# Rotating the query and key heads before their norm factor, and scaling softmax rows on ScalarE, in an eight-core encoder block

## The chip, the cores and the metric

One Trainium2 chip, all 8 cores. Each core runs the same program on its own 64 query tokens of 512; there is no traffic between cores. The metric is the device time in microseconds of the slowest core. Engine names below are those of the profile: PE (TensorE), PEld (its weight loads), DVE (VectorE), ACT (ScalarE), POOL (GpSimd), SP (SyncE).

## The reference

The part around the change is the attention mixer; before it stands a feed-forward half step, behind it an output projection, a cross-attention and a second feed-forward half step.

```python
def rmsnorm(x, g):
    y = xf * lax.rsqrt(jnp.mean(xf * xf, axis=-1, keepdims=True) + RMS_EPS)
    return (y * g)
def _rotate(x, cos, sin):
    x1, x2 = x[..., :F], x[..., F:]
    return jnp.concatenate([x1 * c - x2 * s, x2 * c + x1 * s], axis=-1)
def gqa_axial_attention(q, k, v, q_gain, k_gain, tables):
    q = rmsnorm(q.reshape(B, S, N_KV_HEADS, GQA_GROUP, HEAD_DIM), q_gain)
    k = rmsnorm(k.reshape(B, S, N_KV_HEADS, HEAD_DIM), k_gain)
    q = apply_axial_rope(q, tables)
    k = apply_axial_rope(k, tables)
    def attend(qblk):
        s = jnp.einsum('bqkgd,bskd->bkgqs', qblk, k) * scale
        p = jax.nn.softmax(s, axis=-1)
        return jnp.einsum('bkgqs,bskd->bqkgd', p, v)
```

The sizes: 512 tokens, model width 1024, 16 query heads and 4 key/value heads of 64, feed-forward width 2816, 256 memory tokens. The norm factor of a head is one number for each token and head, so it commutes with the rotation, which mixes features of one head.

## The kernel before, in words

**Layout.** Activations stand transposed, features on partitions. Every core computes the first feed-forward, the keys, the values and the position transform over all 512 tokens, and everything from the queries on for its own 64. Each engine has its own program, written by hand in the order in which it runs; they meet only at semaphores.

**The weight stream.** All weights come in 105 chunks of up to 1 MB that SyncE loads strictly in order (`load`, L398). A chunk goes into a buffer of its own list (`places`): it waits for the chunk that was in the buffer before (`BEFORE`), or, at a buffer's first use, for the event in `SLOT_FREE`. SyncE waits in order, so one load that waits holds all behind it.

```python
V_USED = ("chunk_used", FIRST["v"] + 1)
SLOT_FREE = dict(zip(range(RING, len(raw)), (
    ("chunk_used", FIRST["k"]), ("chunk_used", HI_LAST[2] + 1), ("chunk_used", HI_LAST[3] + 1),
    V_USED, V_USED, V_USED, V_USED, V_USED, ("zt_full", 2), ("q_lo", 2),
```

Chunk 43 is v. Chunk 52 goes into its buffer, and chunks 53 to 57 wait for `V_USED`; chunk 58 waits for the second half of the position products (`zt_full`), 59 for `q_lo`. Chunks up to v are split by ACT (`hi_through`, a rounded high part) and DVE (`lo_through`, L777, the rest) and multiplied in three products (L352 to L354).

**The stage of the change.** After the first feed-forward PE computes k, and then in this order: features of h turned (L1296), q0, norm factors turned, head statistic 0 of the keys (`head_stat(0)`, L1322), q1, two token tiles of v with the q tiles turned between them (`combine`, L1285), head statistic 1 of the queries (`head_stat(1)`), the other two token tiles of v, positions(0) (L1373), the first two scores (L1415, L1416), positions(1), the softmax rows turned (L1422), and so on.

```python
by_token(FIRST["v"], ps_a, S["v_full"], 1)
pe.wait_ge(S["head_neg_half"], 1)
head_stat(1)
half_by_token("v", 1, S["v_full"])
```

**Heads.** `kq` holds the keys (first two columns of 512) and the core's queries (the third). ACT squares them (`head_squares`, L563), PE sums squares by head, ACT forms the inverse root (`head_root`, L569 to L575). DVE ends the factor and applies it with the gain (`head_norm`, L905, L909), swaps the halves of 16 by a shuffle (L912), multiplies by cosine and sine and adds (`rotate`). `roped` counts it. ACT then writes the rounded high parts (`k_high`, `q_high`), DVE the rests (`k_low`, `q_low_part`). The scores wait for `q_lo`.

**Softmax.** For each of eight head groups DVE takes row maxima (L987), ACT the exponentials with their sums (L639), DVE the reciprocal (L992) and the scaled rows (`scale_probs`, L994). PE turns them (`turn_probs`).

Of the kernel before, what the change touches and what calls it, by code (L numbers as in the profile page):

```python
# [158 lines left out]
def encoder_block(nc, xT, memT, stream, gains, head_gains, rope, channel_dft, position_dft, identity,  # L159
                  outT):  # L160
    with ExitStack() as ctx:
        base = -(-nc.sbuf_base // 32) * 32

        def at(name, shape, kib, dt=F32):
            return nc.alloc_sbuf_tensor_at(name, shape, dt, offset=base + int(kib * KIB))
# [45 lines left out]
        rope_cos = at("rope_cos", [P, TOKENS], F + 12)  # L211
        rope_sin = at("rope_sin", [P, TOKENS], F + 14)
# [66 lines left out]
        def turned_bank(u):  # L279
# [23 lines left out]
            "head_factor", "normed", "shuffled", "rope_mul", "roped", "q_gain_scaled",  # L303
# [33 lines left out]
        def wide(ap, n=2):  # L337
            return ap.unsqueeze(1).to_broadcast([P, n, ap.shape[1]])
# [131 lines left out]
        def _(act):  # L470
# [55 lines left out]
            for half in range(2):  # L526
                for j in HALF_PAIRS[half]:
                    c = FIRST[f"gate_up1_{j}"]
                    hi_through(c + 2)
                    act.wait_ge(S["gate_out"], j + 1)  # L530
                    nc.scalar.activation(silu_t[:, :, :], gate_t[:, :, :], ACT.Silu).then_inc(S["silu"], 1)
                    hi_through(c + 3)
                    act.wait_ge(S["product"], j + 1)
                    two = slice(2 * (j - HALF_PAIRS[half][0]), 2 * (j - HALF_PAIRS[half][0]) + 2)
                    copy(ff_hi[:, two, :], up_t[:, :, :]).then_inc(S["ff_hi"], 1)
                for p in range(DOWN_PAIRS):
                    hi_through(FIRST[f"down1_{half}_{p}"] + 3)
                    if half == 1:
                        if p == DOWN_PAIRS - 1:
                            hi_through(FIRST["k"] + 2)  # L540
                        for d in (2 * p, 2 * p + 1):
                            high(d, G_MIX, (S["h_new"], D_TILES + d + 1))
                            square(d, 1, (S["h_new"], D_TILES + d + 1))


            act.wait_ge(S["chunk_used"], FIRST["k"])
            act.dma_start(rope_cos[:, :], rope[0]).then_inc(S["rope_loaded"], 16)
            act.dma_start(rope_sin[:, :], rope[1]).then_inc(S["rope_loaded"], 16)
# [58 lines left out]
            head_squares(1)  # L607
            act.wait_ge(S["token_factor_out"], 1)
            v_out(0)
            v_out(1)  # L610
            head_root(1)
            act.wait_ge(S["h_own_kept"], 1)

# [27 lines left out]

# [29 lines left out]
            exponentials(3)  # L671
            o_rows(0)
# [3 lines left out]
            exponentials(5)  # L676
            o_rows(1)
# [3 lines left out]
            exponentials(7)  # L681
            o_rows(2)
# [90 lines left out]
        def _(dve):  # L773
# [77 lines left out]
            for half in range(2):  # L851
                for j in HALF_PAIRS[half]:
# [12 lines left out]
                    if j == 1:  # L865
                        dve.wait_ge(S["consts_loaded"], 32)
                        nc.vector.tensor_scalar(head_gain[:, 2:3], head_gain[:, 1:2], SCALE, None, ALU.mult)\
                            .then_inc(S["q_gain_scaled"], 1)
                    dve.wait_ge(S["ff_hi"], j + 1)
# [27 lines left out]
            def head_norm(s, between=None):  # L897
                c = head_cols(s)
                g = head_gain[:, 0:1] if s == 0 else head_gain[:, 2:3]
# [8 lines left out]
                dve.wait_ge(S["q_gain_scaled"], 1)  # L908
                nc.vector.scalar_tensor_tensor(head_a[:, c, :], kq[:, c, :], g, head_b[:, c, :],  # L909
                                               ALU.mult, ALU.mult).then_inc(S["normed"], 1)  # L910
                dve.wait_ge(S["normed"], s + 1)
                nc.vector.stream_shuffle(head_c[:, c, :], head_a[:, c, :], [(i + 16) % 32 for i in range(32)])\  # L912
                    .then_inc(S["shuffled"], 1)

            def rotate(s):

                if s == 0:
                    view = lambda t: t[:, 0:2, :]
                    sin, cos = wide(rope_sin[:, :]), wide(rope_cos[:, :])
                else:  # L920
                    view = lambda t: t[:, 2, :].rearrange("p (d t) -> p d t", t=OWN)
                    sin, cos = wide(rope_sin[:, 0:OWN], D_TILES), wide(rope_cos[:, 0:OWN], D_TILES)
                dve.wait_ge(S["rope_loaded"], 32)
                tt(view(head_b), view(head_a), cos, ALU.mult).then_inc(S["rope_mul"], 1)
                dve.wait_ge(S["shuffled"], s + 1)
                tt(view(head_c), view(head_c), sin, ALU.mult).then_inc(S["rope_mul"], 1)
                dve.wait_ge(S["rope_mul"], 2 * s + 2)
                tt(view(kq), view(head_c), view(head_b), ALU.add).then_inc(S["roped"], 1)
# [21 lines left out]
            tt(kq[:, 0:2, :], ps_a[:, :, :], rf, ALU.mult).then_inc(S["k_out"], 1)  # L950
            dve.wait_ge(S["rf_turned"], 1)
# [29 lines left out]
            k_low(kq[:, 0:2, :], k_both, S["k_hi"], S["k_lo"])  # L981
            q_low_part(q_of, q_lo, q_hi, S["q_hi"], S["q_lo"])
# [7 lines left out]
            def scale_probs(t):  # L990
# [17 lines left out]
            scale_probs(0)  # L1008
            scale_probs(1)
# [4 lines left out]
            scale_probs(2)  # L1014
            scale_probs(3)
# [5 lines left out]
            scale_probs(4)  # L1021
            scale_probs(5)
# [3 lines left out]
            scale_probs(6)  # L1026
            scale_probs(7)
# [648 lines left out]
```

## Time and profile before

| what | us |
|---|---|
| median of 5 runs | 606.69 |
| the 5 runs | 607.55, 585.26, 606.69, 607.10, 605.22 |
| the profiled execution | 585.66 |
| its span on the slowest core (core 1) | 583.8 |
| spans of the 8 cores | 579.2 to 583.8 |
| PE busy in the span | 557.9 (96%) |
| DVE busy | 237.4 (41%) |
| ACT busy | 169.2 (29%) |
| POOL busy | 19.6 (3%) |

Times in the views are microseconds from the start of the span. Matmuls are pipelined, so a busy PE isn't PE at its peak, and a row's duration can overlap the next. A releaser in brackets is what ended an engine's idle time by the profile. The slices of the page are 1/40 of the span each, 14.6 us.

### The profile page before, as it was taken

Reading aid. Unit: us, or ns where it says so; the run is one execution under the profiler, and the core shown is the slowest. Engines: PE = TensorE matmul, PEld = TensorE weight load, DVE = VectorE, ACT = ScalarE, POOL = GpSimd, SP = SyncE. Lnnn points to the kernel's source line nnn. Section 1 sums busy time; section 2 is a strip of 40 time slices with the busy share of each in tenths; the row PEclk is TensorE's granted clock in tenths of the full one; section 3 lists DMA queues with packets and bytes.
Section 4 is the critical chain, followed back from the end, with each engine's and each line's share of the span. In section 5 each row is a group of like instructions: output and inputs, shape, how many; then the busy total and the mean of one; then the engine's idle time right before and its main releaser. Section 6 shows DMA issues by size and latency. Waiting matters only on the chain.

```text
span 583.8 us, 7173 instructions; the slowest of 8 cores (579.2 to 583.8 us)
## 1 busy us (share of the span) xinstructions
PE 557.9 (96%) x3097; PEld 437.6 (75%) x3097; DVE 237.4 (41%) x285; ACT 169.2 (29%) x213; POOL 19.6 (3%) x29
## 2 busy tenths in 40 slices
PE   3999999999999999999999999999799899799995
PEld 2888888888888888888888888868775567676663
DVE  2676533433423324434434554566834332211101
ACT  3664311311412202312312531354623312310010
POOL 0000000000000000000000000100007210000000
PEclk9999999999999999999999999999799999999999
DMA  7971311212233232322112233597799999999993
GB/s 187 284 281 73 144 73 58 106 54 63 100 127 142 98 120 84 132 73 78 58 45 85 96 145 144 176 319 262 213 334 315 316 339 343 347 344 342 300 314 115
DMA packets 18030, 105.53 MB, mean 181 GB/s; under 512 B 2256, under 2 KB 2768, under 8 KB 7760
## 3 DMA queue, kind: packets, MB, share of 16 engines
q1 hardware_dynamic: 17424, 104.41, 53.6%
q10 hardware_dynamic: 576, 0.68, 0.4%
q8 instruction: 24, 0.39, 0.3%
q14 instruction: 6, 0.05, 0.0%
HBM read 104.82 MB, written 0.26 MB: 180 GB/s over the span
## 4 chain that ended last, share of the span: by engine, by line
PE 88%; DMA 6%; DVE 4%; ACT 1%; issue 0%; SPq 0%; DVEq 0%
PE ps_b L1263 13%; PE ps_a L352 7%; PE ps_a L353 7%; PE ps_a L354 7%; PE ps_b L352 6%; PE ps_b L353 6%; PE ps_b L354 6%; DMA raw<-stream 5%; PE ps_c L353 4%; PE ps_d L353 4%; PE ps_c L354 4%; PE ps_c L352 4%; PE ps_d L354 4%; PE ps_d L352 4%; PE ps_a L1496 1%; PE ps_a L1485 1%
## 5 line engine op out<-in xcount | busy, mean ns | idle before, releaser
L777 DVE TENSOR_TENSOR w_lo<-raw,w_hi 128x2048 fp32r<-128x2048 f32 (+3 forms) x46 | 81.2, 1775 | 18.8 <-ACT w_hi L486 18.8
L486 ACT ACTIVATE w_hi<-raw 128x2048 fp32r<-128x2048 f32 (+3 forms) x46 | 68.5, 1497 | 55.1 <-PE ps_d L354 24.5
L352 PE MATMUL ps_a<-x_hi,w_hi 128*128 128x512 f32 x176 | 69.5, 395 | 9.6 <-DVE x_lo L794 9.6
L354 PE MATMUL ps_a<-x_hi,w_lo 128*128 128x512 f32 x176 | 69.0, 392 | 0.0
L353 PE MATMUL ps_a<-x_lo,w_hi 128*128 128x512 f32 x176 | 69.0, 392 | 0.0
L352 PE MATMUL ps_b<-x_hi,w_hi 128*128 128x512 f32 x160 | 62.7, 392 | 0.0
L353 PE MATMUL ps_b<-x_lo,w_hi 128*128 128x512 f32 x160 | 62.6, 391 | 0.0
L354 PE MATMUL ps_b<-x_hi,w_lo 128*128 128x512 f32 x160 | 62.5, 391 | 0.0
L1263 PE MATMUL ps_b<-raw,scaled 128*64 128x256 f32 (+1 forms) x448 | 50.3, 375 | 0.0
L352 PEld LDWEIGHTS ps_a<-x_hi,w_hi 128*128 128x128 f32 x176 | 33.3, 189 | 16.7 <-issue 9.8
L1263 PEld LDWEIGHTS ps_b<-raw,scaled 128*64 128x64 f32 x448 | 32.3, 137 | 13.5 <-issue 1.9
L777 DVE TENSOR_TENSOR up_t<-ps_b,row_factor 128x1024 f32<-128x1024 f32 x10 | 12.2, 1224 | 68.4 <-PE ps_b L354 68.4
L353 PEld LDWEIGHTS ps_a<-x_lo,w_hi 128*128 128x128 f32 x176 | 33.3, 189 | 7.1 <-issue 0.2
L354 PEld LDWEIGHTS ps_a<-x_hi,w_lo 128*128 128x128 f32 x176 | 33.3, 189 | 7.0
L486 ACT ACTIVATE ff_hi<-up_t 128x1024 fp32r<-128x1024 f32 x11 | 11.7, 1064 | 91.8 <-DVE up_t L777 91.8
L352 PEld LDWEIGHTS ps_b<-x_hi,w_hi 128*128 128x128 f32 x160 | 30.3, 189 | 6.4
L354 PEld LDWEIGHTS ps_b<-x_hi,w_lo 128*128 128x128 f32 x160 | 30.3, 189 | 6.3
L353 PEld LDWEIGHTS ps_b<-x_lo,w_hi 128*128 128x128 f32 x160 | 30.3, 189 | 6.3
L352 PE MATMUL ps_c<-ff_hi,w_hi 128*128 128x512 f32 x88 | 34.2, 389 | 0.0
L353 PE MATMUL ps_c<-ff_lo,w_hi 128*128 128x512 f32 x88 | 34.2, 389 | 0.0
L354 PE MATMUL ps_c<-ff_hi,w_lo 128*128 128x512 f32 x88 | 34.2, 389 | 0.0
L352 PE MATMUL ps_d<-ff_hi,w_hi 128*128 128x512 f32 x88 | 34.2, 389 | 0.0
(205 smaller groups left out, 760.6 us busy)
## 6 DMA issues: line engine op xcount, KB each, us to landing
raw<-stream SPq DMA_DIRECT2D x79, 1024.0 KB, 15.0
raw<-stream SPq DMA_DIRECT2D x8, 768.0 KB, 5.0
raw<-stream SPq DMA_DIRECT2D x8, 640.0 KB, 4.7
raw<-stream SPq DMA_DIRECT2D x8, 512.0 KB, 24.3
raw<-stream SPq DMA_DIRECT2D x8, 256.0 KB, 11.2
h<-xT SPq DMA_DIRECT2D x4, 512.0 KB, 11.6
mem<-memT SPq DMA_DIRECT2D x1, 1024.0 KB, 14.8
dft<-position_dft SPq DMA_DIRECT2D x1, 256.0 KB, 17.9
```

The costliest lines, as they stand in the source:

```text
L352: nc.tensor.matmul(out, a[0], b[0], start=start, stop=False)
L353: nc.tensor.matmul(out, a[0], b[1], start=False, stop=False)
L354: return nc.tensor.matmul(out, a[1], b[0], start=False, stop=stop)
L486: return nc.scalar.activation(out, in_, ACT.Copy, scale=scale)
L777: return nc.vector.tensor_tensor(out, a, b, op)
L1263: last = nc.tensor.matmul(unit_bank(u)[rows, :], stack[:, k, :], raw[SLOT[c]][:, first:first + cols], start=k == 0, stop=k == k_tiles - 1)
L1485: last = nc.tensor.matmul(ps_a[:, 0, m * MEM_LEN:(m + 1) * MEM_LEN], raw[SLOT[c]][:, k * P:(k + 1) * P], mem[:, k, :], start=k == 0, stop= ...
L1496: last = nc.tensor.matmul(ps_a[:, 1, m * COLS:(m + 1) * COLS], mem[:, k, rows], raw[SLOT[c]][:, k * COLS:(k + 1) * COLS], start=k == 0, st ...
```

## The change

1. Rotation works on the raw projections. `start_rotation(s)` shuffles `kq` into a tile of its own (`partner`) and multiplies it by a shuffled gain and the sine; `finish_rotation(s)` multiplies `kq` by gain and cosine and adds. `head_scale(s)` ends the norm factor and multiplies it in last. For the keys, the start stands right behind `k_out`, the finish behind the scaling of the position table, and both ahead of the low part of v. For the queries, the start stands behind the keys' `head_scale`, the finish behind `k_low`.
2. ACT does `k_high` ahead of the queries' square, and `q_high` ahead of v's last two tiles.
3. The rotation tables are loaded at the start of the first feed-forward's second half, and lie at another place.
4. The multiplication of the softmax rows moves from DVE to ACT, behind the exponentials of each pair.

PE's, POOL's and SP's programs stay as they are.

```diff
@@ ACT, first feed-forward
             for half in range(2):
+                if half == 1:
+                    act.wait_ge(S["chunk_used"], FIRST[f"gate_up1_{HALF_PAIRS[1][0]}"])
+                    act.dma_start(rope_cos[:, :], rope[0]).then_inc(S["rope_loaded"], 16)
+                    act.dma_start(rope_sin[:, :], rope[1]).then_inc(S["rope_loaded"], 16)
...
-            act.wait_ge(S["chunk_used"], FIRST["k"])
-            act.dma_start(rope_cos[:, :], rope[0]).then_inc(S["rope_loaded"], 16)
-            act.dma_start(rope_sin[:, :], rope[1]).then_inc(S["rope_loaded"], 16)
@@ ACT, heads
             unit_out(U["q1"])
-            head_squares(1)
-            act.wait_ge(S["token_factor_out"], 1)
-            v_out(0)
-            v_out(1)
-            head_root(1)
-            act.wait_ge(S["h_own_kept"], 1)
...
+            act.wait_ge(S["h_own_kept"], 1)
+            act.wait_ge(S["token_factor_out"], 1)
             k_high(kq[:, 0:2, :], k_both, (S["roped"], 1), S["k_hi"])
+            head_squares(1)
+            v_out(0)
+            v_out(1)
+            head_root(1)
+            q_high(q_source, q_hi, (S["roped"], 2), S["q_hi"])
             v_out(2)
             v_out(3)
-            q_high(q_source, q_hi, (S["roped"], 2), S["q_hi"])
@@ ACT, softmax, and so for each pair
+            def scale_probs(t):
+                act.wait_ge(S["row_inv"], t + 1)
+                copy(probs[t % 2][:, :], probs[t % 2][:, :], row_inv[:, t:t + 1]).then_inc(S["probs_scaled"], 1)
...
             exponentials(1)
+            scale_probs(0)
+            scale_probs(1)
             turned_even(0)
@@ DVE, second pair of the first feed-forward
+                        nc.vector.stream_shuffle(head_gain[:, 4:7], head_gain[:, 0:3], [(i + 16) % 32 for i in range(32)])\
+                            .then_inc(S["head_gain_shuffled"], 1)
@@ DVE, heads
+            def start_rotation(s):
+                x, other, sin, cos = rope_views(s)
+                nc.vector.stream_shuffle(partner[:, 0:2 - s, :], kq[:, head_cols(s), :], [(i + 16) % 32 for i in range(32)])\
+                    .then_inc(S["shuffled"], 1)
...
+                nc.vector.scalar_tensor_tensor(other, other, head_gain[:, g:g + 1], sin, ALU.mult, ALU.mult)\
+                    .then_inc(S["rope_mul"], 1)
+            def finish_rotation(s):
...
+                dve.wait_ge(S["sq"], s + 1)
+                nc.vector.scalar_tensor_tensor(x, x, head_gain[:, g:g + 1], cos, ALU.mult, ALU.mult)\
+                    .then_inc(S["rope_mul"], 1)
+                dve.wait_ge(S["rope_mul"], 2 * s + 2)
+                tt(x, x, other, ALU.add).then_inc(S["rotated"], 1)
...
+                dve.wait_ge(S["rotated"], s + 1)
+                tt(kq[:, c, :], kq[:, c, :], head_b[:, c, :], ALU.mult).then_inc(S["roped"], 1)
@@ DVE, order of the calls
             tt(kq[:, 0:2, :], ps_a[:, :, :], rf, ALU.mult).then_inc(S["k_out"], 1)
+            dve.wait_ge(S["k_out"], 1)
+            start_rotation(0)
...
-            lo_through(FIRST["v"])
+            finish_rotation(0)
             turned_low(4)
             turned_low(5)
+            lo_through(FIRST["v"])
...
-            head_norm(0, between=lambda: take(1, q_of[:, 4:8, :]))
-            rotate(0)
-            head_norm(1)
-            rotate(1)
+            head_scale(0, between=lambda: take(1, q_of[:, 4:8, :]))
+            dve.wait_ge(S["taken"], 2)
+            start_rotation(1)
...
             k_low(kq[:, 0:2, :], k_both, S["k_hi"], S["k_lo"])
+            finish_rotation(1)
+            head_scale(1)
             q_low_part(q_of, q_lo, q_hi, S["q_hi"], S["q_lo"])
@@ DVE, softmax
-                dve.wait_ge(S["row_inv"], t + 1)
-                nc.vector.tensor_scalar(probs[t % 2][:, :], probs[t % 2][:, :], row_inv[:, t:t + 1], None, ALU.mult)\
-                    .then_inc(S["probs_scaled"], 1)
```

ACT's order between the second q unit (`unit_sb_74`) and the softmax, before. `head_a<-kq` is the queries' square, `v_rows` are the values, `k_both` and `q_hi` the high parts.

```order
L486 ACTIVATE unit_sb_74<-ps_b,own_factor 128x256 [waits own_factor_out,chunk_used]
L563 ACTIVATE head_a<-kq 128x512 [waits taken]
L486 ACTIVATE v_rows<-ps_a,token_factor 128x256 [waits v_full,token_factor_out]
L486 ACTIVATE v_rows<-ps_a,token_factor 128x256 [waits v_full]
L569 ACTIVATE head_a<-ps_c 128x512 [waits head_stat]
L572 ACTIVATE head_b<-head_a 128x512 [waits head_neg_half]
L575 ACTIVATE head_c<-head_b 128x512 [waits head_root]
L486 ACTIVATE k_both<-kq 64x2x512 [waits roped,h_own_kept]
L486 ACTIVATE k_both<-kq 64x2x512 x2
L486 ACTIVATE v_rows<-ps_a,token_factor 128x256 [waits chunk_used] x2
L486 ACTIVATE q_hi<-kq 64x8x64 [waits roped]
```

The same place with the change.

```order
L487 ACTIVATE unit_sb_74<-ps_b,own_factor 128x256 [waits own_factor_out,chunk_used]
L487 ACTIVATE k_both<-kq 64x2x512 [waits roped,token_factor_out,h_own_kept]
L487 ACTIVATE k_both<-kq 64x2x512 x2
L565 ACTIVATE head_a<-kq 128x512 [waits taken]
L487 ACTIVATE v_rows<-ps_a,token_factor 128x256 [waits v_full] x2
L571 ACTIVATE head_a<-ps_c 128x512 [waits head_stat]
L574 ACTIVATE head_b<-head_a 128x512 [waits head_neg_half]
L577 ACTIVATE head_c<-head_b 128x512 [waits head_root]
L487 ACTIVATE q_hi<-kq 64x8x64 [waits roped]
L487 ACTIVATE q_hi<-kq 64x8x64 x3
L487 ACTIVATE v_rows<-ps_a,token_factor 128x256 [waits chunk_used] x2
```

The three copies of `k_both`, with their wait for the roped keys, moved ahead of the queries' square and the statistic behind it; those of `q_hi` moved ahead of the last values.

DVE's order from `k_out` (`kq<-ps_a`) to the first taken q tile (`kq<-ps_d`), before; `w_lo` is the low part of v.

```order
L777 TENSOR_TENSOR kq<-ps_a,row_factor 128x1024 [waits chunk_used,n_factor]
L954 COPY own_factor<-ps_c 64x1 [waits rf_turned]
L954 COPY own_factor<-ps_c 64x1
L955 COPY token_factor<-ps_c 128x4
L959 TENSOR_SCALAR dft<-dft,token_factor 128x128 [waits tables_loaded,token_factor_out]
L959 TENSOR_SCALAR dft<-dft,token_factor 128x128 x3
L777 TENSOR_TENSOR w_lo_154<-raw_133,w_hi_129 128x2048 [waits hi_made]
L937 COPY h_turned<-ps_d 128x512 [waits h_turned] x2
L933 COPY kq<-ps_d 128x256 [waits turned]
```

The same place with the change.

```order
L790 TENSOR_TENSOR kq<-ps_a,row_factor 128x1024 [waits chunk_used,n_factor]
L923 STREAM_SHUFFLE partner<-kq 128x1024 [waits k_out]
L929 SCALAR_TENSOR_TENSOR partner<-partner,head_gain,rope_sin 128x1024 [waits rope_loaded,head_gain_shuffled,shuffled]
L980 COPY own_factor<-ps_c 64x1 [waits rf_turned]
L980 COPY own_factor<-ps_c 64x1
L981 COPY token_factor<-ps_c 128x4
L985 TENSOR_SCALAR dft<-dft,token_factor 128x128 [waits tables_loaded,token_factor_out]
L985 TENSOR_SCALAR dft<-dft,token_factor 128x128 x3
L936 SCALAR_TENSOR_TENSOR kq<-kq,head_gain,rope_cos 128x1024 [waits sq]
L790 TENSOR_TENSOR kq<-kq,partner 128x1024 [waits rope_mul]
L961 COPY h_turned<-ps_d 128x512 [waits h_turned] x2
L790 TENSOR_TENSOR w_lo_155<-raw_134,w_hi_130 128x2048 [waits hi_made]
```

Two instructions came ahead of the factor copies, two ahead of the turned features, and the low part of v went behind all of them (buffer numbers are one higher with the change).

## Rows read from the trace of the kernel before

**Rows 1.** The page, slices of the span: granted PE clock, load rate.
```profile
PEclk9999999999999999999999999999799999999999
GB/s 187 284 281 73 144 73 58 106 54 63 100 127 142 98 120 84 132 73 78 58 45 85 96 145 144 176 319 262 213 334 315 316 339 343 347 344 342 300 314 115
```
**Rows 2.** The chain that ended last, in order of time: start, us, what.
```profile
519.97 3.60 PE ps_b L1263 x32
...
544.76 30.13 DMA raw<-stream
```
**Rows 3.** Windows, core 1: us, busy time of each engine, PE clock, DMA share, GB/s.
```profile
404.80:412.80 8.00, 8.00 (x71) 8.00 (x70) 7.82 (x12) 5.68 (x8) 0.00 (x0) 1.00 0.06 20
412.80:573.60 160.80, 150.11 (x1200) 102.10 (x1198) 46.71 (x101) 37.09 (x82) 16.31 (x19) 0.98 0.99 327
...
416.00:418.00 2.00, 0.24 (x1) 0.27 (x2) 1.84 (x3) 1.35 (x2) 0.00 (x0) 0.76 1.00 274
...
422.00:424.00 2.00, 2.00 (x12) 2.00 (x12) 0.06 (x1) 0.00 (x0) 0.00 (x0) 0.53 0.97 287
```
**Rows 4.** Waits (395 to 430, 540 to 578) and SyncE's issues (402 to 412).
```profile
SPq L398 <- PE ps_a L354: 12.6, 1, 12.6
...
PE ps_b L1263 <- DMA raw<-stream: 1.7, 3, 0.9
...
410.39 2.85 SPq L398 DMA_DIRECT2D raw<-stream  x3
```
**Rows 5.** Timeline of PE: start, us, line, what [idle before <-releaser].
```profile
389.80 1.98 PE L1322 MATMUL ps_c<-head_a,head_ones 128*128 128x512 f32 x4
...
397.55 0.36 PE L352 MATMUL ps_a<-w_hi,x_hi 128*128 128x256 f32 x1
...
403.59 1.02 PE L1322 MATMUL ps_c<-head_a,head_ones 128*128 128x512 f32 x2
...
410.20 3.74 PE L1373 MATMUL ps_d<-dft,h_turned 128*128 128x128 f32 x32
...
417.76 0.76 PE L1415 MATMUL ps_c<-k_both,q_hi 128*128 128x512 f32 x1 [3.82 <-DVE q_lo L777]
```
**Rows 6.** Timeline of DVE, 384 to 416.
```profile
384.68 1.22 DVE L777 TENSOR_TENSOR kq<-ps_a,row_factor 128x1024 f32<-128x1024 f32 x1
...
387.71 0.88 DVE L959 TENSOR_SCALAR dft<-dft,token_factor 128x128 f32<-128x128 f32 x4
390.50 2.29 DVE L777 TENSOR_TENSOR w_lo<-raw,w_hi 128x2048 fp32r<-128x2048 f32 x1 [1.92 <-ACT w_hi L486]
392.71 1.28 DVE L937 COPY h_turned<-ps_d 128x512 f32<-128x512 f32 x2
...
401.27 1.22 DVE L905 SCALAR_TENSOR_TENSOR head_b<-head_c,head_b 128x1024 f32<-128x1024 f32 x1
402.52 1.29 DVE L909 SCALAR_TENSOR_TENSOR head_a<-kq,head_gain,head_b 128x1024 f32<-128x1024 f32 x1
...
403.85 1.33 DVE L912 STREAM_SHUFFLE head_c<-head_a 128x1024 f32<-128x1024 f32 x1
...
413.48 2.47 DVE L777 TENSOR_TENSOR k_both<-kq,k_both 64x1024 fp32r<-64x1024 f32 x2
```
**Rows 7.** Timeline of ACT, 401 to 416.
```profile
401.38 0.63 ACT L563 ACTIVATE head_a<-kq 128x512 f32<-128x512 f32 x1 [3.43 <-DVE kq L933]
...
408.76 3.22 ACT L486 ACTIVATE k_both<-kq 64x1024 fp32r<-64x1024 f32 x3 [2.18 <-DVE kq L777]
...
413.48 2.58 ACT L486 ACTIVATE q_hi<-kq 64x512 fp32r<-64x512 f32 x4 [0.64 <-DVE kq L777]
```
**Rows 8.** Timelines of DVE, POOL and PE at the last softmax pair.
```profile
452.18 3.64 DVE L994 TENSOR_SCALAR probs<-probs,row_inv 128x512 f32<-128x512 f32 x1
...
451.87 3.66 POOL L424 TENSOR_TENSOR mem<-mem,gain 128x2048 f32<-128x2048 f32 x1
...
455.87 0.66 PE L1422 MATMUL ps_c<-ident,probs 128*128 128x128 f32 x4 [2.39 <-DVE probs L994]
```

More of the change, by code:

```diff
@@ L210, in encoder_block @@
         head_c = at("head_c", [P, 3, TOKENS], T + 6)
-        rope_cos = at("rope_cos", [P, TOKENS], F + 12)
-        rope_sin = at("rope_sin", [P, TOKENS], F + 14)
+        partner = at("partner", [P, 2, TOKENS], F + 12)
+        rope_cos = at("rope_cos", [P, TOKENS], F + 20)
+        rope_sin = at("rope_sin", [P, TOKENS], F + 22)
         v_rows = at("v_rows", [P, TOKEN_TILES, N_KV, HEAD_DIM], F + 16)
@@ L302, in encoder_block @@
             "k_out", "sq", "head_stat", "head_neg_half", "head_root", "head_y2", "head_t",
-            "head_factor", "normed", "shuffled", "rope_mul", "roped", "q_gain_scaled",
+            "head_factor", "shuffled", "rope_mul", "rotated", "roped", "q_gain_scaled", "head_gain_shuffled",
             "k_hi", "k_lo", "q_hi", "q_lo", "q_zero",
@@ L671, in _ @@
             exponentials(3)
+            scale_probs(2)
+            scale_probs(3)
             o_rows(0)
@@ L676, in _ @@
             exponentials(5)
+            scale_probs(4)
+            scale_probs(5)
             o_rows(1)
@@ L681, in _ @@
             exponentials(7)
+            scale_probs(6)
+            scale_probs(7)
             o_rows(2)
@@ L868, in _ @@
                             .then_inc(S["q_gain_scaled"], 1)
+                        dve.wait_ge(S["q_gain_scaled"], 1)
+                        nc.vector.stream_shuffle(head_gain[:, 4:7], head_gain[:, 0:3], [(i + 16) % 32 for i in range(32)])\
+                            .then_inc(S["head_gain_shuffled"], 1)
                     dve.wait_ge(S["ff_hi"], j + 1)
@@ L895, in head_cols, with rope_views, head_scale @@
                 return slice(0, 2) if s == 0 else slice(2, 3)
-            def head_norm(s, between=None):
+            def rope_views(s):
+                if s == 0:
+                    return kq[:, 0:2, :], partner[:, :, :], wide(rope_sin[:, :]), wide(rope_cos[:, :])
+                view = lambda t: t.rearrange("p (d t) -> p d t", t=OWN)
+                return (view(kq[:, 2, :]), view(partner[:, 0, :]), wide(rope_sin[:, 0:OWN], D_TILES),
+                        wide(rope_cos[:, 0:OWN], D_TILES))
+            def start_rotation(s):
+                x, other, sin, cos = rope_views(s)
+                nc.vector.stream_shuffle(partner[:, 0:2 - s, :], kq[:, head_cols(s), :], [(i + 16) % 32 for i in range(32)])\
+                    .then_inc(S["shuffled"], 1)
+                dve.wait_ge(S["shuffled"], s + 1)
+                dve.wait_ge(S["head_gain_shuffled"], 1)
+                dve.wait_ge(S["rope_loaded"], 32)
+                g = 4 if s == 0 else 6
+                nc.vector.scalar_tensor_tensor(other, other, head_gain[:, g:g + 1], sin, ALU.mult, ALU.mult)\
+                    .then_inc(S["rope_mul"], 1)
+            def finish_rotation(s):
+                x, other, sin, cos = rope_views(s)
+                g = 0 if s == 0 else 2
+                dve.wait_ge(S["sq"], s + 1)
[3 more added lines that the diff above has]
+                tt(x, x, other, ALU.add).then_inc(S["rotated"], 1)
+            def head_scale(s, between=None):
                 c = head_cols(s)
-                g = head_gain[:, 0:1] if s == 0 else head_gain[:, 2:3]
                 dve.wait_ge(S["head_y2"], s + 1)
@@ L907, in head_norm @@
                 dve.wait_ge(S["head_factor"], s + 1)
[L908 to L928, printed above, removed]
+                dve.wait_ge(S["rotated"], s + 1)
+                tt(kq[:, c, :], kq[:, c, :], head_b[:, c, :], ALU.mult).then_inc(S["roped"], 1)
             def take(u, out):
@@ L988, in row_maxima, with row_inverse @@
                     .then_inc(S["neg_max"], 1)
-            def scale_probs(t):
+            def row_inverse(t):
                 dve.wait_ge(S["probs"], t + 1)
                 nc.vector.reciprocal(row_inv[:, t:t + 1], row_sum[:, t:t + 1]).then_inc(S["row_inv"], 1)
-                dve.wait_ge(S["row_inv"], t + 1)
-                nc.vector.tensor_scalar(probs[t % 2][:, :], probs[t % 2][:, :], row_inv[:, t:t + 1], None, ALU.mult)\
-                    .then_inc(S["probs_scaled"], 1)
             def turned_odd(t):
@@ L1007, in _ @@
             row_maxima(1)
-            scale_probs(0)
-            scale_probs(1)
+            row_inverse(0)
+            row_inverse(1)
             zt_out(1)
@@ L1013, in _ @@
             row_maxima(3)
-            scale_probs(2)
-            scale_probs(3)
+            row_inverse(2)
+            row_inverse(3)
             take(U["gf0"], gate_f[:, 0:4, :])
@@ L1020, in _ @@
             row_maxima(5)
-            scale_probs(4)
-            scale_probs(5)
+            row_inverse(4)
+            row_inverse(5)
             turned_odd(5)
@@ L1025, in _ @@
             row_maxima(7)
-            scale_probs(6)
-            scale_probs(7)
+            row_inverse(6)
+            row_inverse(7)
             turned_odd(7)
```

## The prediction

> **What bounds the kernel now.** I read the page's slices first. PEclk is full almost throughout, and the load rate lies near 340 GB/s from slice 30 to the last but one, against about 100 for most of the run before that [rows 1]. The chain that ended last then says who closes the run: its last long piece is 30.13 us of DMA into the stream buffers, from 544.76, behind a row of PE pieces [rows 2]. The windows confirm it: from 412.8 to 573.6 the DMA engines are busy for 0.99 of the time at 327 GB/s, which is 52.6 MB in 160.8 us; right before, from 404.8 to 412.8, they are all but idle (0.06) [rows 3]. In the last stage TensorE (PE) waits for stream chunks, but only 1.7 us in all [rows 4]. So the end is set by a weight stream that runs without a hole from 412.8 on. PE is nearly level with it, by 1.7 us.
>
> What opens the stream at 412.8? SyncE waits 12.6 us for an L354 product into ps_a and issues three loads from 410.39 [rows 4]. That is the last product of `by_token` on the v chunk (chunk 52 goes into the buffer of v, and the five after it wait on the same event). PE ends v at 410.2, where the position products (L1373) begin [rows 5]. **The end of v on PE is therefore the start of the last 160.8 us.** The stall one sees first, PE waiting 3.82 us at 417.76 for q_lo [rows 5], lies behind that point. By then the stream is loading, and PE's delay is not what it waits for.
>
> **Rotation moved beside the statistic, keys.** A shuffle (1.33 us [rows 6], L912) and a multiply go right behind `k_out`. I take the multiply like the L909 form, 1.29 us, which also has a column of gains [rows 6]. `k_out` ends at 384.68 + 1.22 = 385.90, so these run to about 388.6, and the copies of the norm factors behind them end at about 389.1. PE wants them for its first head statistic at 389.80 [rows 5]: a cover of 0.7 us. Then come the dft scaling (0.88 us), multiply (1.29) and add (1.22 like `k_out`), the two `turned_low` copies (1.28 as a pair) and only now the low part of v (2.29 us [rows 6]): 389.1 + 0.88 + 1.29 + 1.22 + 1.28 + 2.29 = 396.1, where PE wants it at 397.55 [rows 5]: a cover of 1.5 us. This part costs nothing while these covers hold. Beyond them every microsecond is one on the end of v. The bounds of the unseen multiplies are 1.2 us (tensor by tensor, the `k_out` row) and twice that; twice would cost 4 x 1.2 less the covers, some 1 to 3 us.
>
> **What it buys.** The norm tail starts where it does now: L905 at 401.27, 1.22 us [rows 6]. Behind it only one multiply (1.22 like `k_out`) is left in place of L909, shuffle, two multiplies and an add. Keys are roped at 402.5 + 1.25 = 403.8; now `k_high` starts at 408.76 [rows 7]. That is 4.9 us gained on k.
>
> **The order on ScalarE (ACT).** Here the change hurts. `k_high` moves ahead of `head_squares(1)`. Its three copies take 3.22 us [rows 7] and now wait for the roped keys. The square of q, 0.63 us, begins at 401.38 today [rows 7]; it would begin at 403.8 + 3.22 = 407.05 and end at 407.7. PE's order is untouched, so head statistic 1 (today at 403.59 [rows 5]) waits for it, and queued behind it in PE's order stands the whole second half of v. PE is idle from about 403.5 to 407.75: **4.2 us on the end of v**. The DMA gap widens by as much, since nothing else is free to load.
>
> **The clock on top.** Today PE falls idle at 413.9 and the granted clock reads 0.76 of full over 416 to 418, and 0.53 over 422 to 424 [rows 3]: it drops from 2.4 to 1.2 GHz about 3.1 us after PE fell idle and stays there some 6.8 us. The new stall is longer than today's 3.82. If it drops in the same way, the clock is low from 406.7 to 413.5. Statistic 1 and the second half of v are 410.2 - 403.6 = 6.6 us of work at full clock. 5.7 us at half clock do 2.9 of it, and the other 3.7 end at 417.3: **v ends 7.1 us late**. The bounds are 4.2 (no drop) and 4.2 + 6.6 = 10.8 (all of it at half clock); I take 7.1, as the nearest row is a stall of almost this length.
>
> **Queries.** The DVE does the q shuffle and multiply and both `k_low` subtractions (2.47 us [rows 6]) before the statistic is in, instead of behind the roped q. That saves their place, but the statistic is 4 us later: keys' high part 407.05, k_low to 409.6, multiply and add to 411.1, three factor steps (0.7 each, a good half of the 1.22 for twice the columns) to 413.2. Then q_high 2.58 [rows 7] and the two q_lo subtractions, about 1.4 by half of `k_low`: ready at about 417.3. Today PE gets going on it at 417.76 [rows 5]. The scores' operands gain next to nothing. PE comes later itself: v at 417.3 plus the position products 3.74 [rows 5] gives 421.0 for the scores. Today they are at 417.76 and run at half clock, as does most of positions(1) behind them. With the low spell already spent, PE is back within 0.5 us of today's time at the first turned rows. For PE alone this part is a draw.
>
> **Softmax scaling on ScalarE.** Eight multiplies leave the DVE; ScalarE takes eight copies, about 0.6 us each (the square of 128x512 takes 0.63 [rows 7]). For the first three pairs the last scaled row is at most 0.6 us later, behind other PE work. In the last pair DVE's multiply takes 3.64 us beside a 3.66 us GpSimd multiply, and PE waits 2.39 us for it [rows 8]. On ScalarE that goes: 2.4 us off PE, but in the stage which the stream bounds, so nothing off the end. The bounds are 0 and 2.4; I take 0.
>
> **Rope tables.** Both table loads move to the start of the second half, where the slices show the DMA mostly idle [rows 1]. They leave the stretch before the gap, so the gap begins earlier and ends no earlier. 0. The one small shuffle of gains in the second pair is 0 as well, since DVE has slack there.
>
> **Sum.** Profiled execution: 585.66 us, span 583.8 and 1.9 around it. Keys and tables 0, stall 4.2, low clock 2.9, scaling 0: 585.66 + 7.1 = 592.8 us. The median of the runs shown, 606.69, lies 21.0 us above the profiled execution, and one run of the five (585.26) matches it. The profile can't say what those 21 us are. If they lie on PE, PE no longer follows the stream closely, a later stream is covered, and such runs stay near 606 to 608.
>
> **A page's rule that speaks against this sum.** The stream carries 52.6 MB at 327 GB/s [rows 3]. To make up 7.1 us it would have to run at 52.6 MB / 153.7 us = 342 GB/s. The slices do show 347 at best [rows 1], so it isn't out of reach. The Trainium skill (HBM Reference, Specifications) puts the share of a core at about 358 GB/s with both cores of a pair loading. By that the 52.6 MB would take an estimated 146.9 us, the delay would be made up, and the sum would be rival 2's. This trace stays at 327 over the whole stretch, and I keep to it.
>
> **Rivals.**
> 1. The clock holds in the new stall: 4.2 us only, 589.9. For it: PE stays at full clock in its 2.4 us wait at 455 [rows 8]. Against it: the 3.82 us stall did drop it.
> 2. Not slower: the stream makes the delay up and PE becomes the bound. PE is 0.5 us later at the scores, 2.4 us faster at the last pair, and no longer waits 1.7 us: 585.66 + 0.5 - 2.4 - 1.7 = 582.1. It decides from 342 GB/s on. For it: slices at 347. Against: 0.99 busy all the way at 327, so a later start is carried to the end.
> 3. A draw, 585 to 587: roped keys or the v half come out differently from the order read (PE isn't held at statistic 1), so v ends as now. Against it: the orders on both engines are fixed in the code.
> 4. Slower by over 2% (above 597.4): besides the 7.1 us, the covers of 0.7 and 1.5 us break, or PE, now fed at the stream's pace, drops to half clock near the end, where it takes 3.6 us a chunk (1.8 at full clock, two in 3.60 [rows 2]) against the 3.2 us (1.05 MB at 327 GB/s) in which the stream brings one: 0.4 us on each of the last 13 chunks. 592.8 + 1 + 5 = 599.
>
> **Chances.** Forecast 0.62, rival 1 0.12, rival 2 0.08, rival 3 0.10, rival 4 0.08. The likeliest case's own range is 588 to 597. The five runs shown spread over 22 us, however, and the time may be taken at their upper level, so the range goes from 584 to 609. A change of 2% is about what can be told from none here. All cases but the fourth lie within it: faster 0.03, same 0.85, slower 0.12.
>
> **What would show it.** In the profile after: PE idle about 4 us before the second head statistic, waiting for ScalarE's square of q; a low clock right behind that; SyncE's wait for v and the DMA gap longer by 4 to 7 us (to some 420); no idle before the scores; scaled rows without a 3.6 us member; and more PE waits on the stream at the end. If the gap still ends at 413, the central step is wrong; if it ends at 420 and the time doesn't move, the stream's rate was no bound.

## The result

| | before | after |
|---|---|---|
| runs | 10 | 6 |
| median, us | 605.18 | 601.39 |
| lowest to highest, us | 585.26 to 607.55 | 592.33 to 609.65 |
| profiled execution, us (span of its slowest core) | 585.66 (583.8) | 592.33 (590.5) |

The ratio after / before is **1.012, with an interval of 1.0087 to 1.0153**: slower by 1.2%, clear of the noise but under 2%. The runs of both kernels lie at two levels (585 to 587 and 605 to 608 us before; 592 to 594 and 608 to 610 after), the upper one with a lower granted clock on some cores, and the ratio compares the lower levels alone, while the medians mix both in different shares.

The windows of the kernel after, core 1 (us, busy time of PE, PEld, DVE, ACT and POOL, granted clock, DMA share, GB/s):

```profile
404.80:420.00 15.20, 11.30 (x68) 10.30 (x69) 8.50 (x11) 10.47 (x16) 0.95 (x1) 0.78 0.01 2
406.00:408.00 2.00, 0.00 (x0) 0.00 (x0) 0.07 (x2) 1.95 (x3) 0.00 (x0) 0.96 0.01 4
408.00:410.00 2.00, 1.30 (x3) 0.81 (x3) 1.97 (x2) 1.28 (x3) 0.00 (x0) 0.50 0.00 0
414.00:416.00 2.00, 2.00 (x16) 2.00 (x16) 0.85 (x2) 1.06 (x2) 0.95 (x1) 0.84 0.00 0
420.00:580.40 160.40, 151.27 (x1206) 100.78 (x1204) 34.07 (x88) 38.25 (x85) 15.21 (x18) 0.98 0.98 328
```

The stretch with idle DMA engines, 8.0 us before [rows 3], is now 15.2 us. The stretch behind it is what it was, 160.4 us at 328 GB/s against 160.8 at 327, only later. The clock is at half in the window from 408 and back at full within the one from 414.

What SyncE waits for (waits, 395 to 430) and when it issues (its timeline, 412 to 426), and PE's wait in 380 to 430, longest at the end of a line:

```profile
SPq L399 <- PE ps_a L355: 19.6, 1, 19.6
...
418.29 4.37 SPq L399 DMA_DIRECT2D raw<-stream  x6
...
PE ps_c L1347 <- ACT head_a L565: 4.1, 1, 4.1
```

SyncE's wait for the last v product is 7.0 us longer than the 12.6 of [rows 4] and ends with v. In the last stage PE's own waits for the stream grew from the 1.7 us of [rows 4] to 6.0:

```profile
PE ps_b L1288 <- DMA raw<-stream: 6.0, 5, 2.9
```

PE's timeline shows v's end, and why it moved:

```profile
384.44 1.04 PE L1321 MATMUL ps_d<-ident,h 128*128 128x128 f32 x8
...
404.30 0.28 PE L355 MATMUL ps_a<-w_hi,x_lo 128*128 128x256 f32 x1
408.70 2.05 PE L1347 MATMUL ps_c<-head_a,head_ones 128*128 128x512 f32 x2 [4.12 <-ACT head_a L565]
...
413.53 0.41 PE L355 MATMUL ps_a<-w_hi,x_lo 128*128 128x256 f32 x1
...
414.75 0.28 PE L355 MATMUL ps_a<-w_hi,x_lo 128*128 128x256 f32 x1
...
418.10 3.74 PE L1398 MATMUL ps_d<-dft,h_turned 128*128 128x128 f32 x32
421.59 0.47 PE L1440 MATMUL ps_c<-k_both,q_hi 128*128 128x512 f32 x1
...
453.97 1.04 PE L1447 MATMUL ps_c<-ident,probs 128*128 128x128 f32 x8
```

PE stops for 4.12 us at the second head statistic, then works at half clock: a 256-column product shows 0.41 us at 413.53 and 0.28 at 414.75. There is no bracket on the scores, where 3.82 us stood [rows 5], nor on the last pair's turned rows, where 2.39 us stood [rows 8]. ACT's timeline shows what PE waits for:

```profile
404.69 3.21 ACT L487 ACTIVATE k_both<-kq 64x1024 fp32r<-64x1024 f32 x3 [5.90 <-DVE kq L790]
407.93 0.63 ACT L565 ACTIVATE head_a<-kq 128x512 f32<-128x512 f32 x1
```

The square of q stands behind 5.90 us of waiting for the roped keys and their three copies. It began at 401.38 before [rows 7].

Core 1 enters this stage 0.8 us later than before, by a difference upstream that I didn't follow. From here on all times are therefore counted from the first turned feature behind k (L1296 before, L1321 after): "t+" is us behind it. Before that is 383.62 on core 1, after 384.44. So v ends at t+33.66 on core 1 against t+26.58, **7.08 us later**, and the core's span ends 5.9 us later.

### The profile page after: what moved, and what is told of

Read it like the earlier page. It is cut to its first block, busy times and chain, and to the rows that moved or that the text cites. A ratio compares the mean times of both kernels' runs of the same rounds, so it can differ in the third digit from the quotient of the medians.

```text
span 590.5 us, 7176 instructions; the slowest of 8 cores (585.1 to 590.5 us)
## 1 busy us (share of the span) xinstructions
PE 561.6 (95%) x3097; PEld 438.0 (74%) x3097; DVE 229.4 (39%) x279; ACT 173.4 (29%) x221; POOL 19.5 (3%) x29
## 4 chain that ended last, share of the span: by engine, by line
PE 91%; DMA 6%; ACT 1%; DVE 1%; issue 0%; DVEq 0%; SPq 0%; ACTq 0%
PE ps_b L1288 15%; PE ps_a L353 7%; PE ps_a L355 7%; PE ps_a L354 7%; PE ps_b L353 6%; PE ps_b L354 6%; PE ps_b L355 6%; DMA raw<-stream 5%; PE ps_d L353 4%; PE ps_c L353 4%; PE ps_c L354 4%; PE ps_c L355 4%; PE ps_d L355 4%; PE ps_d L354 4%; PE ps_d L1310 1%; DMA h<-xT 1%
## 5 line engine op out<-in xcount | busy, mean ns | idle before, releaser
L487 ACT ACTIVATE w_hi<-raw 128x2048 fp32r<-128x2048 f32 (+3 forms) x46 | 68.4, 1496 | 60.0 <-PE ps_d L355 33.5
L353 PEld LDWEIGHTS ps_a<-x_hi,w_hi 128*128 128x128 f32 x176 | 33.4, 190 | 17.3 <-issue 10.4
L354 PEld LDWEIGHTS ps_a<-x_lo,w_hi 128*128 128x128 f32 x176 | 33.3, 189 | 7.1 <-issue 0.2
L355 PEld LDWEIGHTS ps_a<-x_hi,w_lo 128*128 128x128 f32 x176 | 33.3, 189 | 7.0
L353 PE MATMUL ps_c<-ff_hi,w_hi 128*128 128x512 f32 x88 | 34.2, 389 | 0.0
L354 PE MATMUL ps_c<-ff_lo,w_hi 128*128 128x512 f32 x88 | 34.2, 389 | 0.0
L355 PE MATMUL ps_c<-ff_hi,w_lo 128*128 128x512 f32 x88 | 34.2, 389 | 0.0
L353 PE MATMUL ps_d<-ff_hi,w_hi 128*128 128x512 f32 x88 | 34.2, 389 | 0.0
```

The lines of the kernel that those rows point to most:

```text
L353: nc.tensor.matmul(out, a[0], b[0], start=start, stop=False)
L354: nc.tensor.matmul(out, a[0], b[1], start=False, stop=False)
L355: return nc.tensor.matmul(out, a[1], b[0], start=False, stop=stop)
L487: return nc.scalar.activation(out, in_, ACT.Copy, scale=scale)
```

## The experiments

Each table row is the median over the eight cores of one profile (g2: over the four cores whose clock was full); the profiles come from several chips, so a difference of 1 us at the end means little between them. g1 to g4 are repeats on one chip.

| kernel | end of v | scores | first rows turned | end of span |
|---|---|---|---|---|
| before | t+26.6 | t+34.2 (waits 3.8) | t+41.5 | t+199.1 |
| after | t+33.5 | t+37.0 | t+41.7 | t+205.0 |
| e1 square of q first | t+26.6 | t+33.9 (waits 3.5) | t+40.5 | t+200.2 |
| e2 softmax scaling on DVE | t+33.3 | t+36.8 | t+41.7 | t+204.6 |
| e3 before, square of q late | t+37.9 | t+43.1 | t+47.9 | t+210.6 |
| e4 34 idle products in the stall | t+34.8 | t+38.3 | t+43.6 | t+207.2 |
| f1 18 idle products | t+30.9 | t+34.4 | t+39.3 | t+201.5 |
| f2 before, one chunk loaded early | t+26.6 | t+34.2 | t+40.3 | t+197.5 |
| f3 orders mended | t+26.6 | t+30.4 | t+35.0 | t+199.6 |
| f4 mended, one chunk early | t+26.6 | t+30.4 | t+35.0 | t+196.3 |
| g1, the kernel of e1 | t+26.6 | t+33.9 (waits 3.5) | t+40.0 | t+197.6 |
| g2, the kernel after | t+33.4 | t+36.9 | t+41.6 | t+205.8 |
| g3, the kernel of f3 | t+26.6 | t+30.4 | t+35.0 | t+197.9 |
| g4, the kernel of f4 | t+26.6 | t+30.4 | t+35.0 | t+195.2 |

**One line of order (e1, g1).** The kernel after with the square of q ahead of the high parts of the keys on ACT:

```diff
+            head_squares(1)
             act.wait_ge(S["h_own_kept"], 1)
             act.wait_ge(S["token_factor_out"], 1)
             k_high(kq[:, 0:2, :], k_both, (S["roped"], 1), S["k_hi"])
-            head_squares(1)
```

> The changed kernel with one line moved: ACT squares the queries ahead of the keys' high parts again. Theory A (the last 160 us are a full weight stream that starts when PE ends v): PE's wait at head statistic 1 goes, v ends near 410 to 411 instead of 418, the DMA gap ends near 413, and the time is that of the kernel before: ratio 0.998 to 1.003, though PE idles some 3.5 us before the scores again. Rival B (the rotation's new place on the DVE, or the scaling on ACT, costs the time): ratio stays near 1.012.

Measured: ratio 1.0053 (1.0009 to 1.0096). The stall at the statistic is gone, v ends at t+26.6 as before, and the wait before the scores is back. In the waits of 395 to 450, core 1:

```profile
PE ps_c L1440 <- DVE q_lo L790: 3.5, 1, 3.5
```

Run once more beside others, the same kernel:

> The kernel of e1 again, since its ratio of 1.005 came with a lowered PE clock on every core. Theory A: v ends 26.6 us behind k, the end comes as in the kernel before, ratio 0.997 to 1.003. If the ratio stays at 1.005, some 3 us of the change's loss are in neither the stall nor the clock behind it.

Its one run at the lower level took 587.27 us, that of before on the same chip 587.69; v ended at t+26.6 again, and the span ended 8.2 us earlier than that of the kernel after on this chip (g1 and g2 in the table). So the 7 us hang on where this 0.63 us square stands in ACT's order, and DVE's early rotation work does not delay v. The half per cent that e1's ratio leaves has an interval that barely excludes zero, and g1's single run does not show it; if it is real, its cause is open.

**The scaling back on DVE (e2).** The kernel after, without `scale_probs` on ACT:

```diff
-            def scale_probs(t):
-                act.wait_ge(S["row_inv"], t + 1)
-                copy(probs[t % 2][:, :], probs[t % 2][:, :], row_inv[:, t:t + 1]).then_inc(S["probs_scaled"], 1)
...
                 nc.vector.reciprocal(row_inv[:, t:t + 1], row_sum[:, t:t + 1]).then_inc(S["row_inv"], 1)
+                dve.wait_ge(S["row_inv"], t + 1)
+                nc.vector.tensor_scalar(probs[t % 2][:, :], probs[t % 2][:, :], row_inv[:, t:t + 1], None, ALU.mult)\
+                    .then_inc(S["probs_scaled"], 1)
```

> The changed kernel with the softmax rows scaled on the DVE again. Theory A: the end doesn't move, ratio 1.010 to 1.014, while the slow last multiplication (3.6 us beside POOL) and a PE wait of up to 2.4 us may come back. Rival C (PE's time in the softmax stage counts, so the scaling on ACT hid a part of the loss): ratio near 1.016. Rival D (the scaling on ACT is what costs): ratio near 1.000.

Measured: 1.0105 (1.0068 to 1.0142), and the end at t+204.6 against t+205.0. Which engine scales the rows does not matter for the end. The multiplication of 3.6 us did not come back, though: the longest one takes 0.86 us, and PE has no such wait. So the 2.4 us that PE waited in the kernel before are not part of this test.

**The order alone, on the kernel before (e3).** Here the rotation stays where it was:

```diff
-            head_squares(1)
             act.wait_ge(S["token_factor_out"], 1)
-            v_out(0)
-            v_out(1)
-            head_root(1)
...
             k_high(kq[:, 0:2, :], k_both, (S["roped"], 1), S["k_hi"])
+            head_squares(1)
+            v_out(0)
+            v_out(1)
+            head_root(1)
```

> The kernel before with only ACT's order changed: the keys' high parts stand ahead of the queries' square, everything else as before. Keys are roped at 408.7 there, so the square ends near 412.7 and PE waits about 9 us at head statistic 1. Theory A: v ends 9 to 12.5 us late (with the low clock), and the time rises by as much: 594 to 598, ratio 1.015 to 1.021. Rival B (the order on ACT is harmless, the rotation costs): ratio 1.000.

Measured: 1.0252 (1.0162 to 1.0343), more than the 1.015 to 1.021 expected, though the interval reaches into it. The time was 616.89, not 594 to 598, beside 602.07 for the kernel before on that chip. PE's timeline on core 4, whose first turned feature is at 389.76:

```profile
418.89 2.05 PE L1322 MATMUL ps_c<-head_a,head_ones 128*128 128x512 f32 x2 [9.00 <-ACT head_a L563]
...
427.21 3.74 PE L1373 MATMUL ps_d<-dft,h_turned 128*128 128x128 f32 x32
```

The stall is 9.0 us, since the keys are roped later in this kernel. The v chunk ends 11.3 us later than before and the span 11.5 us later. Two delays of v, 6.9 and 11.3 us, come out at the end as 5.9 and 11.5: v's end is carried there nearly one for one. And with the old rotation the same order costs more: rotating early made the order cheaper, and did not cause the loss.

**Filling the stall (e4, f1).** To part the wait itself from the low clock behind it, PE runs products whose result nobody reads. e4 has 34 of them, f1 has 18:

```diff
+            pe.wait_ge(S["h_turned_act"], 6)
+            pe.wait_ge(S["h_turned_dve"], 2)
+            for _ in range(18):
+                nc.tensor.matmul(ps_d[:, 1, 0:P], ident[:, :], head_ones[:, :], start=True, stop=True)
             pe.wait_ge(S["head_neg_half"], 1)
             head_stat(1)
```

> The changed kernel with 34 matmuls of 128 columns whose result nobody reads, about 4 us, put on PE where it waits for the queries' square. If the low clock behind the stall is a part of the cost (theory A: 4.2 us stall and 2.9 us low clock), the clock stays full, v ends some 3 us earlier than in the changed kernel (near 415) and the ratio falls from 1.012 to about 1.007. If only the stall counts (rival), the ratio stays at 1.012.

Measured: 1.0121 (0.9998 to 1.0244), v at t+34.8. A miss of the design: I had sized the products too short. All 34 took 7.6 us, more than the stall, so they delayed v by themselves. Sized anew:

> As e4, but with 18 idle matmuls instead of 34: in e4 the 34 took 7.6 us, so 18 take 4.0 and just fill the stall of 4.1. From the first turned feature (the end of k) to the end of v the kernel before takes 26.6 us and the changed one 32.4 to 33.7. If the low clock is a part of the cost (theory A), v now ends at 30.7 to 31.0 on every core whose clock isn't lowered otherwise; if not, at 32.4 to 33.7. The end moves by as much: ratio 1.006 to 1.008 against 1.012.

PE's timeline on core 6, first turned feature at 386.29 (the 18 products are the x36 row, two records each), and two windows of it:

```profile
406.28 4.18 PE L1387 MATMUL ps_d<-head_ones,ident 128*128 128x128 f32 x36
410.55 1.10 PE L1347 MATMUL ps_c<-head_a,head_ones 128*128 128x512 f32 x2
...
417.23 3.74 PE L1402 MATMUL ps_d<-dft,h_turned 128*128 128x128 f32 x32
...
408.00:410.00 2.00, 2.00 (x21) 2.00 (x20) 0.22 (x1) 1.95 (x3) 0.00 (x0) 1.00 0.01 4
412.00:414.00 2.00, 2.00 (x19) 2.00 (x19) 1.93 (x4) 1.55 (x3) 0.00 (x0) 1.00 0.03 8
```

PE is held for the same time, but the clock reads 1.00, and v ends at t+30.9: 4.4 us late, where it is 6.9 late with PE idle. The end moves by 2.4 us against before (t+201.5), where it moves by 5.9 in the kernel after. So the low clock costs 2.5 us of v (1.5 to 2.8 by core, as v ends between t+32.4 and t+33.7 in the kernel after and at t+30.9 on every core here), and up to 3.5 of the end. The medians of the f kernels, without a ratio, are 603.74 (f1), 598.48 (f2), 598.04 (f3) and 596.76 (f4), beside 599.89 for before.

**What the end follows (f2, f3, f4, g3, g4).** f3 gives PE all it could want: ACT squares q and takes its root before the keys' high parts, and DVE ropes q before the keys' low parts.

```diff
@@ ACT
+            head_squares(1)
             act.wait_ge(S["h_own_kept"], 1)
             act.wait_ge(S["token_factor_out"], 1)
-            k_high(kq[:, 0:2, :], k_both, (S["roped"], 1), S["k_hi"])
-            head_squares(1)
             v_out(0)
             v_out(1)
             head_root(1)
+            k_high(kq[:, 0:2, :], k_both, (S["roped"], 1), S["k_hi"])
@@ DVE
-            k_low(kq[:, 0:2, :], k_both, S["k_hi"], S["k_lo"])
             finish_rotation(1)
             head_scale(1)
+            k_low(kq[:, 0:2, :], k_both, S["k_hi"], S["k_lo"])
```

f2 leaves the orders of before and takes one chunk of the stream out of the six that wait for v. It goes into a weight buffer that is free at the end of k:

```diff
-SLOT, BEFORE = places(RING, {FIRST["gf0"]: 3, FIRST["ga1"] + 1: 5, FIRST["ya1"]: 2, FIRST["co0"] - 1: 2,
+SLOT, BEFORE = places(RING, {FIRST["gf0"]: 4, FIRST["ga1"] + 1: 4, FIRST["ya1"]: 2, FIRST["co0"] - 1: 2,
...
-        raw_kib = [*(16 + 8 * b for b in range(RING)), F + 24, hi_kib[2], hi_kib[3], X, X + 8, X + 16, hi_kib[0],
+        raw_kib = [*(16 + 8 * b for b in range(RING)), F + 24, hi_kib[2], hi_kib[3], hi_kib[0], X, X + 8, X + 16,
...
-            V_USED, V_USED, V_USED, V_USED, V_USED, ("zt_full", 2), ("q_lo", 2),
+            ("chunk_used", FIRST["k"] + 1), V_USED, V_USED, V_USED, V_USED, ("zt_full", 2), ("q_lo", 2),
```

f4 is both edits in one.

> The kernel before, and one stream chunk of 1 MB no longer waits for v: the buffer in the high part of k, free when k is done, comes into use one place earlier in the stream. The hole in the stream shrinks by 3 us. Theory A with PE 1.7 us behind the stream: the time falls by 1 to 3 us, ratio 0.995 to 0.998. Rival (the hole before v's end doesn't bound anything): 1.000.

> The changed kernel with ACT's order: square of q, values, q root, then the keys' high parts; and on the DVE the queries' rotation and scaling ahead of the keys' low parts. By the durations shown PE has neither the 4.1 us wait at head statistic 1 nor the 3.8 us wait before the scores, and the clock stays full. Theory A: v ends where it did before (26.6 us behind k), the stream starts no earlier, so the ratio is 0.997 to 1.001 although PE saves some 7 us: PE waits on the stream at the end instead. Rival (PE's own stalls bound the time): ratio 0.988.

> f3 and the earlier chunk of f2 together. Theory A: the stream ends 3 us earlier and PE can follow: ratio 0.993 to 0.996, the best of the kernels here. Rival (PE bounds, not the stream): same as f3.

PE's timeline in f3, core 6 (first turned feature at 385.43), and its waits from 420 to 585:

```profile
412.02 3.74 PE L1398 MATMUL ps_d<-dft,h_turned 128*128 128x128 f32 x32
415.83 0.47 PE L1440 MATMUL ps_c<-k_both,q_hi 128*128 128x512 f32 x1
...
PE ps_b L1288 <- DMA raw<-stream: 9.4, 9, 1.9
```

PE comes to the scores at t+30.4 without a wait, 3.8 us earlier than before, and to the first turned rows 6.5 us earlier. Yet the span ends at t+199.6 (before: t+199.1). What PE gained it stands about later, 9.4 us waiting for the stream. f2 gains nothing on PE's side up to the scores and ends 1.6 us earlier than before; f4 ends 3.3 us earlier than f3. So it is the loads and not PE that the end follows. I ran f3, f4 and the kernel after once more together, on another chip:

> The changed kernel itself, beside the others on one chip: ratio 1.010 to 1.014, v ends 32.4 to 33.7 us behind k.

> The kernel of f3 again: ratio 0.997 to 1.001, v at 26.6, the scores at 30.4 without a wait (34.1 before).

> The kernel of f4 again: ratio 0.992 to 0.996, faster than g3 by 2 to 3 us, with PE's program the same and only one chunk loaded earlier.

The runs at the lower level on this chip, in us: before 587.69; the kernel after 590.95 and 592.70; f3's kernel 587.57; f4's kernel 583.11, 583.26, 583.97 and 584.45. On cores at full clock the kernel after ended v at t+33.4 again. The table has the rest: f3's kernel (g3) turns its first rows 5 us before e1's (g1) and ends no earlier, and f4's (g4), with the same program on PE, ends 2.7 us before f3's. Windows of f3's kernel (g3, core 6), then of f4's (g4, core 1, first turned feature at 384.29):

```profile
413.00:573.00 160.00, 150.88 (x1209) 100.00 (x1208) 34.43 (x89) 38.80 (x85) 15.21 (x18) 0.99 0.98 328
```

```profile
404.00:408.00 4.00, 4.00 (x31) 3.52 (x30) 3.87 (x7) 3.39 (x6) 0.00 (x0) 1.00 0.70 293
408.00:413.00 5.00, 5.00 (x46) 5.00 (x45) 3.83 (x4) 4.85 (x7) 0.95 (x1) 1.00 0.02 3
413.00:570.00 157.00, 150.42 (x1214) 101.34 (x1214) 35.54 (x90) 40.02 (x88) 15.17 (x18) 0.99 0.97 328
```

In f4's kernel the early chunk still moves from 404 to 408, where the others are all but idle. The hole shrinks by about 3 us, the stretch at 328 GB/s by as much, from 160 to 157. The 4.0 us from 587.7 (before) to 583.7 (mean of the four) make f4's kernel the fastest here: 0.993 of before (of its one run at that level on this chip), and 0.986 of the mean of the two runs of the kernel after, 591.8.

## Why the prediction was right, and where it was wrong

- **The end of v opens the stream, and the stream sets the end: held, and shown for cores at full clock.** The later v came out at the end (after, e3), a PE faster by 6.5 us did not (f3), and a smaller hole did (f2, f4).
- **The stall at the second statistic, 4.2 us:** 4.12 us, from the very order on ACT that was read. e1 shows that this order is its cause.
- **The low clock, 2.9 us:** the clock fell as in the row it was sized by. With both terms v is 7.08 us late on core 1, 7.1 predicted. On cores 0, 2 and 6 the clock was back sooner (it reads 0.93 to 1.00 in 411 to 413, against 0.50 on core 4), and v is 5.8 to 5.9 us late, so the term is 1.7 there. f1 gives 2.5 in the median. Rival 1, in which the clock holds, is what f1 makes happen, and it is not what the change did.
- **The covers for the keys' early rotation:** they held. In DVE's timeline `token_factor`'s copies end at 389.86, with PE's first statistic at 390.63, and the low part of v ends at 396.62, with its first product at 398.38.

```profile
389.70 0.16 DVE L981 COPY token_factor<-ps_c 128x4 f32<-128x4 f32 x1
...
394.34 2.28 DVE L790 TENSOR_TENSOR w_lo<-raw,w_hi 128x2048 fp32r<-128x2048 f32 x1
```

- **Queries:** the scores begin at 421.59 without a wait (420.8 if the 0.8 us from upstream is left out), 421.0 predicted; the first turned rows lie 0.2 us from where they were (t+41.7 and t+41.5), within the 0.5 allowed.
- **Scaling on ACT, 0 at the end:** e2 agrees. The DVE multiply of 3.64 us is gone, but the move to ACT need not be the reason: the long GpSimd multiply starts at 459.40 in the kernel after, behind the last scaled row, and in e2, with the scaling on DVE, no long multiply stands either.
- **Rivals 2 and 3:** PE was held at statistic 1, so rival 3's condition did not occur, and the stream did not make the delay up. I had weighed the Trainium skill's share of about 358 GB/s for a core (HBM Reference, Specifications) against the trace's 327. The trace decides: 328 GB/s over 160 us in the kernel after, and the same in f3's and f4's, where the hole differs.
- **Rival 4:** PE did drop to a low clock near the end, but only for some 6 us (0.82 in 565 to 570, 0.50 in 570 to 575, 0.99 in 575 to 580), so the 5 us of price did not come. The last windows of core 1 in the kernel after, and the product row at the lowest point:

```profile
550.00:570.00 20.00, 14.03 (x114) 7.85 (x115) 0.97 (x3) 2.22 (x4) 0.00 (x0) 0.96 1.00 341
570.00:580.00 10.00, 9.89 (x68) 5.54 (x66) 0.85 (x2) 0.42 (x1) 0.00 (x0) 0.75 0.87 282
...
568.99 3.68 PE L1288 MATMUL ps_b<-raw,ff_own 128*64 128x256 f32 x16 [2.92 <-DMA raw<-stream]
```

**The step that failed is the last one of the sum: the level.** 592.8 was worked out at the profiled execution's level (585.66 + 7.1), and there 592.33 was measured. But the median of the runs shown stood at 606.69, and the 21.0 us between the two had no place in the sum. Read against that median, 592.8 is a fall of 2.3%, where the kernel became 1.2% slower. The runs showed that each level moves by an amount of its own. At the lower one the time rose by some 7 us, from 585.3 to 586.9 before to 592.3 to 594.4 after. At the upper one it rose by 2.6 us: the six runs of before lie at 605.15 to 607.55 with a median of 605.98, and seven of the kernel after (four of them further runs, taken beside the six of the table; one more took 666.48) at 606.72 to 609.65 with a median of 608.56. So the prediction's aside on such runs, "stay near 606 to 608", came out nearly, and the ratio 1.012 does not carry up: it would give 614. The delay should have been priced against the time before of its own level.

A likely reason stands in the profile of g2. On four of its cores the granted clock is low over most of the last stage. Windows of core 1, which is one of them, and of core 3, which is not, and core 3's longest wait there:

```profile
430.00:570.00 140.00, 137.10 (x911) 88.75 (x907) 27.97 (x74) 31.94 (x71) 15.18 (x18) 0.80 0.98 316
```

```profile
430.00:570.00 140.00, 131.83 (x1057) 87.00 (x1055) 29.23 (x80) 33.65 (x75) 15.21 (x18) 0.99 1.00 329
...
PE ps_b L1288 <- DMA raw<-stream: 7.2, 8, 2.2
```

Core 1 never waits for the stream in that stage and ends at t+221.5; core 3 waits 7.2 us for it and ends at t+206.2. So on core 1 PE sets the end, and a stream that starts later need not be felt, as the prediction supposed. In the profiles of g1 and g3, however, the low stretch (0.81) lies between 50 and 150 us, ahead of the stage, and the stream sets the end as usual. Which kind the upper runs of the kernel before were, no trace shows, so this reason stays unproven; why the clock is low on such cores is open too.

**Luck in the number.** That 592.33 lies so near 592.8 is in part luck. The span grew by 6.7 us (583.8 to 590.5): 5.9 of them in the stage, where the sum had 7.1, and 0.8 upstream, where it had nothing.

Two smaller things stay open: why core 1 enters the stage 0.8 us later, and why 7 us at v come out as 5.9 at the end in the kernel after while in e3 11.3 come out as 11.5. The differences are of the size by which the cores of one profile differ (t+195.7 to t+200.8 at the end, before).

## What to carry to other kernels

Look for the event that opens the last long transfer, and price every edit by what it does to that event; here a 0.63 us square decided 7 us, and 6.5 us gained by PE elsewhere bought nothing. When a step is moved ahead on one engine, ask what short instruction with a waiting consumer now stands behind it: moving that one line back gave the 7 us back. And where a kernel's runs lie at more than one level, say for each level what sets the end there, and price the change against that level's own time: 7 us at one level here were 2.6 at the other.

## What the runs showed of the hardware

- A stall of 4.1 us on PE costs more than itself: the clock read 0.50 in the window after it and PE's work of the next microseconds took 2.5 us longer. With 18 unread products in the same stall (4.18 us) it read 1.00.
- Such a 128x128 fp32 product took 4.18 / 18 = 0.23 us and stands in the trace as two records. The position products take as long: 16 of them are the x32 row of 3.74 us. In e4 I had counted a product as one record, 0.12 us, and that made it miss.
- A DVE multiply of 128x512 that takes 0.49 us by itself took 3.64 beside a GpSimd multiply of 3.66 [rows 8], and the two ended within 0.3 us. It also happened in f2: the timelines of DVE and POOL on core 6 show 3.18 beside 3.60, again both ending within 0.3 us.

```profile
451.42 3.60 POOL L424 TENSOR_TENSOR mem<-mem,gain 128x2048 f32<-128x2048 f32 x1
452.12 3.18 DVE L994 TENSOR_SCALAR probs<-probs,row_inv 128x512 f32<-128x512 f32 x1
```
